# Second part of the mLSTM weights: 45 of 48 subtractions go from GpSimd to VectorE

### What does this kernel compute?

```python
def mlstm_mixer(x, w_in, conv_w, conv_b, w_q, w_k, w_v, w_ig, b_ig, w_fg, b_fg, g_out, skip, w_out):
    xm, z = jnp.split(x @ w_in, 2, axis=-1)
    xc = jax.nn.silu(causal_depthwise_conv(xm, conv_w, conv_b))
    q, k = blockdiag_proj(xc, w_q), blockdiag_proj(xc, w_k)
    v = blockdiag_proj(xm, w_v)
    ...
    h = mlstm_chunkwise(heads(q), heads(k), heads(v), ig, lf)
    ...
    h = (h.astype(x.dtype) + skip * xc) * jax.nn.silu(z)
    return h @ w_out
```

### What was edited?

GpSimd keeps the first three subtractions (and the small expansion of w_q, w_k, w_v, the L603 row of the same loop). The other 45 become VectorE instructions of the same shape, each with its wait for ScalarE's rounding, set by hand into VectorE's program: one behind each convolution, and the rest between the steps of the gates and of the heads. VectorE first waits for GpSimd's three.

```diff
+        SECOND_BY_POOL = 3
...
-            def second_part(i):
+            for i in range(SECOND_BY_POOL):
                 landed, hi, lo = m_weights(i)
                 pool.wait_ge(sem("w_hi"), i + 1)
                 nc.gpsimd.tensor_tensor(lo, landed, hi.bitcast(F32), ALU.subtract).then_inc(sem("w_lo"), 1)
-
-            for i in range(3):
-                second_part(i)
...
-                second_part(c + 3)
-            for i in range(IC + 3, 3 * IC):
-                second_part(i)
...
+            def second_part(i):
+
+                landed, hi, lo = m_weights(i)
+                dve.wait_ge(sem("w_hi"), i + 1)
+                V.tensor_tensor(lo, landed, hi.bitcast(F32), ALU.subtract).then_inc(sem("w_lo"), 1)
+
+            dve.wait_ge(sem("w_lo"), SECOND_BY_POOL)
...
                     last.then_inc(sem("conv_done"), 1)
+                    second_part(c + SECOND_BY_POOL)
...
             V.tensor_scalar(M.lf, M.pre[:, :, M_HEADS:], 0.0, None, ALU.min).then_inc(sem("pre_ready"), 1)
+            for c in range(2):
+                second_part(IC + SECOND_BY_POOL + c)
...
+            for c in range(2, 4):
+                second_part(IC + SECOND_BY_POOL + c)
             dve.wait_ge(sem("b_made"), 1)
...
+            second_part(IC + SECOND_BY_POOL + 4)
             dve.wait_ge(sem("a_turned"), 1)
...
+            for c in range(5, 8):
+                second_part(IC + SECOND_BY_POOL + c)
             dve.wait_ge(sem("max_spread"), 1)
...
+                if h < 3:
+                    second_part(IC + SECOND_BY_POOL + 8 + h)
...
+                if h == 0:
+                    for i in range(IC + SECOND_BY_POOL + 11, 2 * IC):
+                        second_part(i)
+                if h == M_HEADS - 1:
+                    for i in range(10, 12):
+                        second_part(2 * IC + i)
                 turned_head(h, 0)
                 if h:
                     u_second_part(h - 1)
+                for i in ((0, 1), (2, 3, 4), range(5, 10), ())[h]:
+                    second_part(2 * IC + i)
             turned_head(M_HEADS - 1, 1)
             combined(M_HEADS - 1)
+            for i in range(12, 14):
+                second_part(2 * IC + i)
             u_second_part(M_HEADS - 1)
+            for i in range(14, 16):
+                second_part(2 * IC + i)
```

### What does the profiler show before the change?

One profiled execution on the slowest core, in us unless ns is written; L12 is line 12 of the kernel. 1 busy time (PEld: TensorE's weight loads), 2 busy tenths in 40 slices (PEclk: granted clock), 3 DMA queues, 4 the chain that ended last, 5 costly groups with the idle time before them and its releaser, 6 DMA issues.

```text
span 853.5 us, 11428 instructions
## 1 busy us (share of the span) xinstructions
PE 794.4 (93%) x4480; PEld 462.9 (54%) x4480; DVE 278.3 (33%) x524; ACT 212.8 (25%) x361; POOL 177.5 (21%) x144
## 2 busy tenths in 40 slices
PE   7999979999999999798998979989699999999995
PEld 2867444344434443498887978667443444334441
DVE  1435361010101110447776374894610110001013
ACT  1224041011001101434443644531311110111013
POOL 2130040000000000146564646475300000000000
PEclk9999989999999999869999979989899999999998
DMA  9963547999999999722221323128789999999951
GB/s 337 398 253 144 197 197 306 422 421 420 421 421 423 420 422 422 331 99 99 99 94 55 146 74 127 50 83 364 292 344 421 421 419 422 420 422 422 422 224 49
DMA packets 35592, 245.90 MB, mean 288 GB/s; under 512 B 4320, under 2 KB 5088, under 8 KB 7008
## 3 DMA queue, kind: packets, MB, share of 16 engines
q1 hardware_dynamic: 35552, 245.36, 70.5%
HBM read 244.29 MB, written 1.05 MB: 287 GB/s over the span
## 4 chain that ended last, share of the span: by engine, by line
PE 78%; DVE 16%; ACT 3%; issue 2%; DMA 1%; SPq 0%; DVEq 0%; ACTq 0%
PE bank L1518 26%; PE bank L1539 13%; PE bank L1546 7%; PE bank L1479 6%; DVE arena L1161 6%; PE bank L1359 3%; PE bank L1347 2%; PE bank L1567 2%; PE bank L1569 2%; PE bank L1303 2%; DVE arena L1203 2%; PE bank L1565 2%; PE bank L1705 1%; PE bank L1706 1%; PE bank L1707 1%
## 5 line engine op out<-in xcount | busy, mean ns | idle before, releaser
L1518 PE MATMUL bank<-ring,arena 128*64 128x512 f32 x768 | 168.1, 594 | 0.0
L1518 PEld LDWEIGHTS bank<-ring,arena 128*64 128x64 f32 x768 | 54.1, 137 | 104.8 <-issue 104.8
L593 POOL TENSOR_TENSOR w_lo<-ring,w_hi 128x1024 fp32r<-128x1024 f32 x32 | 80.7, 2532 | 136.6 <-ACT w_hi L646 136.5
L1539 PE MATMUL bank<-ring,arena 128*64 128x512 f32 x384 | 85.0, 595 | 0.3
L1134 DVE TENSOR_TENSOR arena<-arena,bank 128x512 f32<-128x512 f32 x16 | 11.0, 688 | 220.3 <-ACT arena L737 220.3
L573 POOL TENSOR_TENSOR arena<-arena 128x256 f32<-128x256 bf16 x16 | 9.8, 612 | 346.6 <-DVE arena L1081 337.5
L1569 PE MATMUL bank<-xT_r,w_lo 128*128 128x256 f32 (+1 forms) x264 | 77.6, 294 | 0.0
L737 ACT ACTIVATE arena<-bank 128x512 f32<-128x512 f32 x16 | 9.6, 598 | 246.0 <-PE bank L1518 246.0
L1479 PEld LDWEIGHTS bank<-arena 128*128 128x128 bf16 x864 | 54.3, 102 | 15.4 <-issue 15.2
L1479 PE MATMUL bank<-arena 128*128 128x128 bf16 x864 | 58.7, 227 | 2.1 <-DVE arena L1081 2.1
L1546 PE MATMUL bank<-arena 128*128 128x512 f32 x128 | 59.3, 605 | 0.0
(11 more groups left out here) (282 smaller groups left out, 1125.4 us busy)
## 6 DMA issues: line engine op xcount, KB each, us to landing
ring<-in_moe SPq DMA_DIRECT2D x144, 1024.0 KB, 13.4
arena<-in_moe SPq DMA_DIRECT2D x48, 1024.0 KB, 14.9
ring<-in_mlstm SPq DMA_DIRECT2D x24, 1024.0 KB, 4.9
ring<-in_mla_o SPq DMA_DIRECT2D x1, 4096.0 KB, 24.5
ln_gb<-in_ln SPq DMA_DIRECT2D x4, 1024.0 KB, 8.9
ring<-in_mla_ukv SPq DMA_DIRECT2D x1, 2048.0 KB, 15.4
ring<-in_mla_in SPq DMA_DIRECT2D x3, 576.0 KB, 8.1
ring<-in_mla_uq SPq DMA_DIRECT2D x1, 1536.0 KB, 11.0
```

Source lines behind the costliest of these rows:

```text
L593: nc.gpsimd.tensor_tensor(lo, landed, hi.bitcast(F32), ALU.subtract).then_inc(sem("w_lo"), 1)
L1518: last = mm(bank[4 + m][side[e], :], E.xg[:, k, side[e]], w[:, m, e], start=(k == 0), stop=(k == DC - 1), skip_group_check=True)
L1539: last = mm(bank[5 - half][side[e], :], E.hT[:, f, side[e]], w[:, ff, e], start=(f == 0), stop=(f == FC - 1), skip_group_check=True)
```

### How long did it take before?

| | |
|---|---|
| time, median of 3 runs | 857.57 us (856.08 to 858.78) |
| span of the profiled execution | 853.5 us (its own time isn't among what was kept) |
| mLSTM stage in that trace | about 358 to 590 us |
| busy: TensorE, VectorE, ScalarE, GpSimd | 794.4, 278.3, 212.8, 177.5 us |
| GpSimd's subtractions, L593 | 48, of 2532 to 2541 ns |
| chain that ended last | TensorE 78%, VectorE 16%, ScalarE 3% |

### What was predicted before the run?

The prediction took the mLSTM stage as bound by TensorE nearly everywhere, and by VectorE where TensorE waits for it. Gains of 2.8 + 2 + 5.1 + 3 - 1.5 = 11.4 us gave 846 us, 838 to 853 in 8 of 10 cases.

### What happened to the run time?

The edit saved 2.7% of the run time.

| | before | after |
|---|---|---|
| time, median | 858.17 us (4 runs, 856.08 to 858.91) | 832.94 us (4 runs, 831.48 to 834.63) |
| ratio after to before, 95% interval | | 0.9727 (0.9708 to 0.9746) |
| span of the profiled execution | 853.5 us | 832.8 us (its own time 834.63 us) |
| busy: TensorE, VectorE, ScalarE, GpSimd | 794.4, 278.3, 212.8, 177.5 us | 788.2, 275.8, 214.2, 66.9 us |

The kernel is 23.4 us faster by the ratio (858.17 x 0.0273), about twice the forecast of 11.4; the two medians differ by 25.2 us. So the traces show where the gain lies, but some 3 us less of it than the ratio gives.

What follows compares the result with a forecast made beforehand.

Steps and rivals of the forecast that it cites:

- the hold-up and its size: Convolution turns: GpSimd's subtraction shuts VectorE out of SBUF; third tap 2.46 us against 0.50; VectorE wins about 0.7 us per turn.
- the copy of q between two of its products: Steady convolution turns: TensorE is short by only 0.41 us, waiting for this copy, and that wait stays.
- the 2 us behind the last convolution: Behind the last convolution: TensorE wins back some 2 us of idle time.
- The 2.8 us of the first turns: First convolution turns: TensorE wins back 2.8 us of idle time.
- the 5.1 us for which TensorE waited there: Before the running maximum: TensorE wins back 5.1 us of idle time, as the eight steps lose their stalls.
- The 2 us hoped for from the clock: Running maximum stretch, at granted clock 0.81: without the pause about 2 us should come back.
- The heads: Among the heads: 1 us should come back.
- The loss that the prediction set against these gains: Last head: five subtractions before its norm and two before its last part make 3.5 us of idle time grow by about 1.5.
- This part of the sum: Behind the convolutions: 5.1 us before the running maximum, plus 3 for clock and heads, less 1.5 at the last head.
- The prediction's way to a slower kernel: Heads: VectorE's fixed order makes TensorE wait; seven subtractions (8.7 us) on the path, early gains halved: about 860 us; slower 0.05.

Runs made afterwards that it cites:

- the seven runs: The kernel before, unchanged, run seven more times beside the four experiment kernels: 858.62 us.

### Why the kernel became faster, and why by twice the forecast

**The main cause.** While GpSimd subtracted one piece of the weights (2.5 us), a tap of VectorE's convolution could not finish. That lengthened the ring of VectorE and ScalarE (convolution, SiLU, copy of the next piece) to 5.54 us per turn, above the 4.83 us that TensorE needs. The chain of before shows the ring without a piece of TensorE in it (L797 and L785 are ScalarE's copies of v and of the next piece, L1156 and L1161 the convolution, L790 the SiLU):

```profile
391.01 0.36 ACT arena L797
391.37 0.28 ACT arena L785
391.65 0.03 issue
391.68 0.43 DVE arena L1156
392.11 0.03 issue
392.13 0.49 DVE arena L1161
392.63 0.03 issue
392.65 0.50 DVE arena L1161
393.15 0.02 issue
393.18 2.49 DVE arena L1161
395.67 0.02 issue
395.69 0.43 ACT arena L790
```

Keeping GpSimd's subtraction out of the time of the taps made the turns TensorE's again: the convolution turns took 86.6 us for 101.5. Two runs show it from both sides: with all subtractions left on GpSimd and only begun behind the convolution, the kernel took 842.2 us (858.6 before); with the change made and useless subtractions of the old size put back on GpSimd, it took 852.5 (832.9 without). In the convolution turns GpSimd's being slower at a subtraction is not what cost the time: in the first of these runs it still made all of them, and the turns took 84.9 us. In the trace of before none of TensorE's products waited for a second part of the weights, which is what the subtraction makes; one weight load waited 0.3 us for such a part.

**Right: the hold-up and its size.** The prediction read the third tap's 2.46 us against 0.50 as VectorE being shut out by GpSimd, and put a subtraction on VectorE at 1.24 us; after, the three taps take 1.92 us together and a subtraction 1.22.

**Wrong: "in the steady turns TensorE is short by only 0.41 us, the copy of q between two of its products, and that stays".** The prediction took this wait for a round trip: TensorE makes the product, VectorE copies it, TensorE goes on. But the program makes the scores one turn behind the products: the copy that a score product waits for is of the product of the turn before. It was late only because it stands behind the third tap in VectorE's program. The rows of before show it, seen rightly:

```profile
392.13 3.52 DVE L1161 SCALAR_TENSOR_TENSOR arena<-arena,cols 128x256 f32<-128x256 f32 x3
395.58 0.41 DVE L1173 COPY arena<-bank 128x256 f32<-128x256 f32 x1
...
392.74 2.64 POOL L593 TENSOR_TENSOR w_lo<-ring,w_hi 128x1024 fp32r<-128x1024 f32 x1 [2.00 <-ACT w_hi L646]
...
394.93 0.71 PE L1610 MATMUL bank<-arena 128*128 128x136 f32 x4
```

The taps (L1161) end at 395.65, 0.27 us behind GpSimd's subtraction (L593). The copy (L1173) starts as the taps end and has no idle time in front of it; this turn's products (L1610) end by the profile at 395.64, and that coincidence looked like the cause. Had it been a round trip, the wait would have stayed. In the steady turns it went altogether: after, the copy ends some 1.8 us ahead of the score product that needs it, and TensorE's waits for that copy fall from 8.1 us in nine to 1.0 us in one, behind the last convolution. Three more waits of before, 2.9 us in all, went with them: there a score product waited for VectorE to take a head's scores out, behind the same tap and copy.

What a steady turn won was 0.7 us, not nothing: 61.0 us for eleven turns became 53.4 (394.13 to 455.15, and 392.35 to 445.74, by the starts of the q, k, v products). In a turn with the copy's wait that is the 0.41 of idle time, and the rest in TensorE's products around the pause, which ran closer together. A second term was too small: the 2 us behind the last convolution became 4.8 us (12.76 us from 455.15 to the end of the last score product, and 7.96 from 445.74). TensorE's wait for the last copies fell there from 2.71 us to 0.99, and its 23 products from that wait on took 3.47 us for 5.34, at a granted clock of 1.00 for 0.68. The 2.8 us of the first turns came as 2.65. So the convolution stage was forecast at 4.8 us (2.8 in the first turns, 2 behind the last) and gave 14.9 in the traces (7.6 + 4.8 + 2.65, less 0.2 ahead of them); moved alone, its 16 subtractions gave 15.5 us.

**Right in kind: the rest.** Behind the convolutions the eight steps of the running maximum lost their stalls (13.1 us to 3.3), and the 5.1 us for which TensorE waited there went: 5.05 us. The 2 us hoped for from the clock came as 2.03: the granted clock of the stretch behind the wait rose from 0.74 to 0.86, and the eight products that spread the maximum took 1.92 us for 3.77. The heads gave 1.02 us for 1. The loss that the prediction set against these gains, VectorE's subtractions ahead of the last head's part, was forecast at 1.5 us and is 1.04, and by the reason given: in the chain of after, that stretch ends in ScalarE's roundings, two subtractions and the gating, before TensorE turns the head and goes on (L1716, L1731):

```profile
544.80 1.04 ACT w_hi L643
545.84 0.02 issue
545.86 2.36 DVE w_lo L1147 x2
548.23 0.80 DVE arena L1251 x2
549.02 0.14 issue
549.16 1.08 PE bank L1716 x4
550.24 0.75 PE bank L1731
```

This part of the sum was 6.6 us; the 29 later subtractions, for z and the way out, moved alone gave 10.5 (8.7 to 13.1 by the interval). The traces of before and after show 7.6 of them: 5.05 + 2.03 + 1.02 - 0.01 - 1.04 + 1.04 - 0.49, the stretches from the first pieces of z to the layer norm. Where the other 2.9 us lie stays open; the traced execution of before (853.5 us) was 3.4 us shorter than the median span of the seven runs that the 10.5 are measured against (856.9), so some of them may be missing from the trace of before.

**The other side.** The prediction's way to a slower kernel was VectorE's fixed order, which might make TensorE wait for pieces at each head. It cost the 1.04 us above; no other stretch of the heads got longer by more than 0.01 us. Ahead of the gates, where the prediction put no cost, TensorE lost 0.49 us: two of VectorE's subtractions (2.45 us from 466.80) stand there before the step that TensorE's turning of the gates waits for.

### What carries over to other kernels?

Where an instruction of one engine takes several times as long as its equal neighbour, look at what another engine was doing until it ended; that engine's work costs time although the profile shows nobody waiting for it. Moving such work in time, by one wait, can be worth as much as moving it to another engine: for the 16 subtractions beside the convolutions 16.4 us against 15.5. And before calling a wait a round trip that must stay, find which turn's data it is for, and what stood in front of the producer in its own program.

### What did the runs show of the hardware?

How completely VectorE is held was not expected. The time for which it is held does not go by the size of its instruction: in the trace of before, an instruction of two elements per partition took nearly as long (1.92 us) as the third tap of 256 (2.49 us). VectorE in the last head, and GpSimd beside it, from the timeline:

```profile
554.69 1.29 DVE L1256 BATCH_NORM_STATS2 arena<-bank 128x6 f32<-128x512 f32 x2
556.01 1.92 DVE L1258 TENSOR_TENSOR arena<-arena 128x2 f32<-128x2 f32 x1
557.86 0.23 DVE L1260 BATCH_NORM_AGGREGATE arena<-arena 128x2 f32<-128x6 f32 x2
558.12 0.17 DVE L1262 RECIPROCAL arena<-arena 128x2 f32<-128x2 f32 x1
558.33 1.96 DVE L1265 TENSOR_TENSOR arena<-arena 128x2 f32<-128x2 f32 x1
...
555.52 4.75 POOL L593 TENSOR_TENSOR w_lo<-ring,w_hi_tail 128x1024 fp32r<-128x1024 f32 x2
```

The product of two SBUF tensors is held, 1.92 us where it takes 0.16 with GpSimd idle; by the rows it gets in about where one GpSimd instruction gives way to the next (half of the 4.75 us puts that at 557.9, an estimate). The reciprocal and the aggregation, with one SBUF input, run through (0.17 us, and 0.23 for two), and the statistics, which read PSUM, take 0.65 us each as they do after. With GpSimd's subtraction moved behind the convolution, a scaling of one SBUF tensor (128x256 fp32) was held too, 1.10 us for 0.41. In the run with spare work VectorE's own subtraction, begun 0.24 us behind GpSimd's, took 3.42 us for 1.22 and ended 1.09 us behind it.

The Trainium skill, GPSIMD Engine Reference, section 8 (Key points), says that GpSimd shares its SBUF interfaces with VectorE and contends with VectorE instructions that have two SBUF inputs or run in a 2-port mode. The held instructions with two SBUF inputs agree with it (1.92 us for 0.16); which mode the held scaling ran in no row here tells. The Trainium skill, GPSIMD Engine Reference, section 4.1 (Engine selection), puts GpSimd at about half VectorE's speed for two inputs; here the means are 2.54 us against 1.22.

The hold goes the other way as well: in the run with spare work, GpSimd's expansion of the small weights (128x256), 0.61 us on most turns, took 1.60 us in a turn in which VectorE's subtraction had begun 0.09 us ahead of it.
